# A decoder layer with experts: blocks of 128 tokens that add into the output, three buffers for the later modulation pieces, and six more early casts

**Profiler page.** The page is one execution under the profiler, slowest core; times in us unless marked ns, Lnnn a source line. Parts: engine busy times, 40 slices in busy tenths (PEclk is TensorE's granted clock), DMA queues, the critical chain, the costliest instruction groups (busy, mean ns, idle before and its releaser), DMA issues.

```text
span 3434.6 us, 42028 instructions; the slowest of 8 cores (3408.7 to 3434.6 us)
## 1 busy us (share of the span) xinstructions
PE 2496.7 (73%) x15089; PEld 1387.3 (40%) x15256; DVE 1032.8 (30%) x1856; ACT 1039.0 (30%) x1804; POOL 476.6 (14%) x641
## 2 busy tenths in 40 slices
PE   3345883577677777777489997728878989999970
PEld 1112441233323232332134443316656766767750
DVE  3422442322322323332211123442212223232324
ACT  0311212235446445644411111203323333333320
POOL 1000000100000000000001100023222332333300
PEclk8667996788888788888699998858989999999995
DMA  9854868697999999999979985378999999999979
GB/s 159 183 90 67 147 124 177 100 113 104 125 116 128 124 120 120 127 125 113 112 103 125 124 114 144 115 186 190 210 231 232 224 219 230 224 225 232 217 209 327
DMA packets 157160, 545.81 MB, mean 159 GB/s; under 512 B 47904, under 2 KB 112032, under 8 KB 127968
## 3 DMA queue, kind: packets, MB, share of 16 engines
q0 software_dynamic: 140976, 455.87, 78.6%
q1 hardware_dynamic: 14832, 78.86, 7.9%
q10 hardware_dynamic: 1152, 8.39, 0.6%
HBM read 942.58 MB, written 203.73 MB: 334 GB/s over the span
## 4 chain that ended last, share of the span: by engine, by line
PE 52%; DMA 21%; ACT 10%; DVE 6%; issue 5%; another core or an unknown queue 3%; POOL 1%; ACTq 0%; DVEq 0%; SPq 0%; POOLq 0%
PE ps L501 22%; PE ps L2080 11%; DMA big<-D_w_ada 4%; DMA big<-D_xs,big 4%; ACT big L2111 4%; DMA big<-D_w_pab 3%; PE ps L1715 3%; DMA D_y<-big 3%; PE ps L329 2%; PE ps L2094 2%; DMA big<-D_y 2%; PE ps L1461 2%; PE ps L1446 2%; DMA big<-D_w_up_e 1%
## 5 line engine op out<-in xcount | busy, mean ns | idle before, releaser
L501 PE MATMUL ps<-big 128*128 128x512 bf16 (+3 forms) x3823 | 879.9, 388 | 181.4 <-DVE big L1560 88.6
L501 PEld LDWEIGHTS ps<-big 128*128 128x128 bf16 (+2 forms) x3904 | 378.8, 101 | 655.9 <-issue 258.5
L2080 PE MATMUL ps<-big 128*128 128x256 bf16 x4992 | 566.8, 276 | 48.8 <-DVE big L2146 23.3
L2080 PEld LDWEIGHTS ps<-big 128*128 128x128 bf16 x4992 | 493.2, 99 | 125.4 <-issue 57.0
L2111 ACT ACTIVATE big<-ps,big 128x256 bf16<-128x256 bf16 x624 | 288.9, 599 | 373.4 <-PE ps L2060 370.9
L2146 DVE SCALAR_TENSOR_TENSOR big<-ps,big 128x512 f32<-128x512 f32 x312 | 224.0, 748 | 240.1 <-DMA D_y<-big 140.7
L2094 PE MATMUL ps<-big 128*128 128x512 bf16 x1209 | 275.0, 380 | 15.2 <-ACT big L2111 9.5
L2139 DVE TENSOR_TENSOR big<-ps,big 128x512 bf16<-128x512 f32 x78 | 54.0, 692 | 529.6 <-PE ps L2080 498.8
L2094 PEld LDWEIGHTS ps<-big 128*128 128x128 bf16 x1248 | 118.5, 98 | 161.1 <-issue 33.0
L1533 ACT ACTIVATE big<-ps,big 128x512 bf16<-128x512 f32 x224 | 138.5, 638 | 79.4 <-PE ps L1446 79.4
L329 PE MATMUL ps<-big 128*1 128x512 bf16 x256 | 81.6, 490 | 104.8 <-DMA big<-D_w_ada 104.5
(11 more groups left out here) (317 smaller groups left out, 2415.4 us busy)
## 6 DMA issues: line engine op xcount, KB each, us to landing
big<-D_w_ada POOLq DMA_DIRECT2D x24, 2048.0 KB, 16.0
D_bf_up<-D_w_up_e POOLq DMA_DIRECT2D x16, 2048.0 KB, 76.0
D_bf_gate<-D_w_gate_e POOLq DMA_DIRECT2D x16, 2048.0 KB, 83.4
D_bf_down<-D_w_down_e POOLq DMA_DIRECT2D x16, 2048.0 KB, 74.2
big<-D_w_gate_e POOLq DMA_DIRECT2D x16, 2048.0 KB
big<-D_bf_up POOLq DMA_DIRECT2D x16, 2048.0 KB
big<-D_w_down_e POOLq DMA_DIRECT2D x16, 2048.0 KB
big<-D_bf_gate POOLq DMA_DIRECT2D x16, 2048.0 KB
```

Of the source, the lines that this page charges most:

```text
L501: i = pe.matmul(bank(b)[0:m, 0:n], w[:, kc, m0:m0 + m], rhs[:, kc, t0:t0 + n], start=(kc == 0), stop=(kc == nk - 1))
L2080: i = pe.matmul(bank(b)[:, h * CAP:(h + 1) * CAP], w[:, kc, fc * 128:(fc + 1) * 128], xgT[s % 2][:, kc, :], start=(kc == 0), stop=(kc == K ...
```

**Starting point.**

| what | value |
|---|---|
| time, median of 3 runs | 3450.95 us (3447.53 to 3567.18) |
| the profiled execution's own time | 3436.14 us |
| its span, slowest core (core 4) | 3434.6 us |
| spans of the 8 cores | 3408.7 to 3434.6 us |
| mean granted TensorE clock, by core | 0.852 to 0.859 of full speed |
| TensorE busy, share of the span | 2496.7 us, 73% |
| VectorE, ScalarE, GpSimd busy | 1032.8, 1039.0, 476.6 us |
| moved by DMA | 545.81 MB, mean 159 GB/s |
| HBM read, written | 942.58 MB, 203.73 MB |

**Task.**

```python
cond = silu(c)
mod = cond @ w_ada + b_ada                    # 6 x 2048 numbers for each sequence
sh_a, sc_a, gt_a, sh_m, sc_m, gt_m = split(mod, 6)
h = rmsnorm(x, norm_mix_g) * (1 + sc_a) + sh_a
x = x + gt_a * hybrid_mixer(h, ...)           # attention (8 heads) and mLSTM (8 heads), merged, @ w_out
h = rmsnorm(x, norm_ffn_g) * (1 + sc_m) + sh_m
x = x + gt_m * hier_moe(h, ...)

def hier_moe(t, ...):
    g_logits = t @ w_group + b_group
    g_sel = argmax(g_logits)                  # one group of 8 experts for each token
    e_in = (t @ w_router + b_router)[g_sel]
    top_p, top_i = top_k(softmax(e_in), 2)    # two experts of that group
    weights = softmax(g_logits)[g_sel] * top_p / sum(top_p)
    for each expert e:                        # w_gate, w_up: 2048 x 512, w_down: 512 x 2048
        out += comb[:, e] * (silu(t @ w_gate_e[e]) * (t @ w_up_e[e])) @ w_down_e[e]
```

**Patch.** Four parts. The first: expert blocks hold 128 tokens in place of 256, with 15 units in place of 7, so 47 steps. Gate and up now have the tokens stationary and the weights moving, 512 columns at a time, and the activation is transposed before down; down is one step behind. The results are added by the scatter itself into the output, which already holds the middle value; `y_d`, `xmid_d` and the last pass are gone. A scatter waits until the one before it has landed. The second: the later modulation pieces go through three buffers, two of them in places that the heads use afterwards, and the gate weights and k/v work of the context stage are put in another order. The third: in the heads, attention's query normalization gets turns of its own, and the string of turns is another one. The fourth: six more expert matrices are cast to bf16, in the output projection.

```diff
-CAP = 256
-N_UNIT = 7
-NBLK = 2 * N_EXP + 2 * N_UNIT
+CAP = 128
+N_UNIT = 15
+NBLK = N_EXP + N_UNIT
...
-        wada_l = A.get(KC * 512, BF16, shape=[KC, 512])
+        wada_l = [x.rearrange("p h t -> p (h t)").rearrange("p (k n) -> p k n", n=512) for x in (oaT, hmT)] + [A.get(KC * 512, BF16, shape=[KC, 512])]
...
         def later_pool(g, n):
-            if n > 8:
-                g.wait_ge(*W("pe_adl", "mm", n - 1))
-            g.dma_start(out=wada_l.rearrange("p (a k) n -> p a (k n)", a=4), in_=w_ada[n].rearrange("p (a n) -> p a n", a=4)).then_inc(*J("wadl", n))
-            later_gate_pool(g, n - 1)
+            m = n % 3
+            if n >= 11:
+                later_gate_pool(g, n - 3)
+            if n == 10:
+                g.wait_ge(*W("pe_ada", "col", 7))
+            g.dma_start(out=wada_l[m].rearrange("p (a k) n -> p a (k n)", a=4), in_=w_ada[n].rearrange("p (a n) -> p a n", a=4)).then_inc(*J("wadl%d" % m, n))
...
-        EARLY = [i for i in range(3 * N_EXP) if i % 2]
+        EARLY = [i for i in range(3 * N_EXP) if i % 2 or i % 16 == 8]
...
+        CTX_PIECES, OWN_PIECES = {1: 8, 2: 9, 3: 10, 5: 11, 6: 12}, {1: 21, 3: 22, 5: 23}
...
         def ctx_pool(g):
-            for n in range(8, 13):
+            later_pool(g, 8)
+            later_pool(g, 9)
+            later_pool(g, 10)
+            after(g, ("v_rope", "end"), ("a_rope", "end"))
+            gate_pool(g, "gc", tab_c)
+            kv_pool(g, "kc", kv_c)
+            later_pool(g, 11)
+            ctx_head_w_pool(g, 0)
+            for n in range(12, 15):
                 later_pool(g, n)
...
         def ctx_pe(pe):
             after(pe, ("consts_b", "all"))
-            norm_pe(pe, "nc", {2: 8, 3: 9, 5: 10, 6: 11, 7: 12})
+            norm_pe(pe, "nc", CTX_PIECES)
             after(pe, ("v_nc", "hT", 7, 1))
             gate_mm_pe(pe, "gc", tab_c)
+            kv_pe(pe, "kc", kv_c)
             gate_tr_pe(pe, "gc", tab_c, False)
-            kv_pe(pe, "kc", kv_c)
...
-        TURNS = "tmtmtmttmttm" + "".join("ttt" + ("m" if j < 10 else "") for j in range(10)) + "tt"
+        TURNS = "tmtmtmtmttmttm" + "tttm" * 9 + "ttttt"
...
-                yield
-                queries(0)
-                yield
-                queries(1)
-                yield
+                for tg in range(2):
+                    queries(tg)
+                    yield
+                    query_norms(tg)
+                    yield
...
             wout_w_pool(g, 3)
+            experts_bf16_pool(g, 48, 6)
...
-                    sp.dma_start(out=xmid_d[m * 128:(m + 1) * 128, :], in_=xb[m % 2]).then_inc(*J("xmid%d" % (m % 2), m))
+                    sp.dma_start(out=out_d[m * 128:(m + 1) * 128, :], in_=xb[m % 2]).then_inc(*J("xmid%d" % (m % 2), m))
...
-            if e % 4 == 3 and e // 4 < N_UNIT:
-                steps.append(("u", e // 4))
+            if e % 2 and e // 2 >= 1:
+                steps.append(("u", e // 2 - 1))
...
         def scatter_pool(g, s):
-            for blk in range(2):
-                g.wait_ge(*W("v_moe", "y", s, blk, 3))
-                g.indirect_dma_start(out=y_d, out_offset=bass.IndirectOffsetOnAxis(ap=tabs[:, place(s, blk), 1:2], axis=0),
-                                     in_=yb[s % 2][blk], in_offset=None, bounds_check=bound["y"], oob_is_err=False).then_inc(*J("ysc%d%d" % (s % 2, blk), s))
+            if s == 0:
+                after(g, ("xmid0", 6), ("xmid1", 7))
+            g.wait_ge(*W("v_moe", "y", s, 3))
+            if s:
+                g.wait_ge(*W("ysc%d" % ((s - 1) % NY), s - 1))
+            g.indirect_dma_start(out=out_d, out_offset=bass.IndirectOffsetOnAxis(ap=tabs[:, place(s), 0:1], axis=0),
+                                 in_=yb[s % NY], in_offset=None, bounds_check=bound["x"], oob_is_err=False, compute_op=ALU.add).then_inc(*J("ysc%d" % (s % NY), s))
...
             for s in range(NS):
+                gather_pool(g, s + 4)
+                for k in [(s, "g"), (s, "u")] + ([(s - 1, "d")] if s else []):
+                    weights_pool(g, at_piece[k] + NR)
                 if s:
                     scatter_pool(g, s - 1)
-                weights_pool(g, NR + 3 * s)
-                weights_pool(g, NR + 3 * s + 1)
-                gather_pool(g, s + 3)
-                weights_pool(g, NR + 3 * s + 2)
             scatter_pool(g, NS - 1)
...
             for s in range(NS):
-                for n, k in enumerate("gu"):
-                    i0 = 3 * s + n
+                for k in "gu":
+                    i0 = at_piece[s, k]
                     w = ring[i0 % NR].rearrange("p (k n) -> p k n", n=512)
                     pe.wait_ge(*W("ring%d" % (i0 % NR), i0))
...
+                    b = take(pe)
+                    for kc in range(KC):
+                        if k == "g" and kc % 8 == 0:
+                            pe.wait_ge(*W("a_moe", "tr", s, kc // 8))
+                        i = pe.matmul(bank(b), xgT[s % 3][:, kc, :], w[:, kc, :], start=(kc == 0), stop=(kc == KC - 1))
+                    i.then_inc(*I("pe_moe", k, s))
...
+                if s:
+                    down_pe(pe, s - 1)
+                tokens_pe(pe, s + 2)
+                b = take(pe)
+                pe.wait_ge(*W("v_moe", "u", s))
+                for fc in range(4):
+                    i = pe.transpose(bank(b, BF16)[:, fc * 128:(fc + 1) * 128], sg[s % 2][:, fc * 128:(fc + 1) * 128], ident_b)
...
                 route_act(a)
                 moe_act(a)
-                final_act(a)
```

More of the change, by code:

```diff
@@ L287, in ada_end_dve @@
             v.scalar_tensor_tensor(gsc_a, modT[:, 16:32], 1.0, smallp[:, SP_GMIX:SP_GMIX + 16], ALU.add, ALU.mult).then_inc(*I("v_ada", "end"))
-        later_top = SBUF_BYTES - 4096 - 20480
+        later_top = SBUF_BYTES - 4096 - 28672
         A.top = later_top
-        wada_l = A.get(KC * 512, BF16, shape=[KC, 512])
-        rowb_l = A.get(512, F32, parts=1)
-        badab_l = A.get(512, F32, parts=1)
+        wada_l = [x.rearrange("p h t -> p (h t)").rearrange("p (k n) -> p k n", n=512) for x in (oaT, hmT)] + [A.get(KC * 512, BF16, shape=[KC, 512])]
+        rowb_l = [A.get(512, F32, parts=1) for _ in range(3)]
+        badab_l = [A.get(512, F32, parts=1) for _ in range(3)]
         cosC = A.get(T, BF16, parts=64)
@@ L345, in later_row_dve @@
             v.wait_ge(*W("pe_adl", "mm", n))
[L346 to L351, removed]
+            v.wait_ge(*W("badl%d" % (n % 3), n))
+            if 12 <= n - 3 < 20:
+                v.wait_ge(*W("pe_adl", "col", n - 3))
+            elif n >= 11:
+                v.wait_ge(*W("gt%d" % (n % 3), n - 3))
+            v.tensor_tensor(rowb_l[n % 3], bank(pe_bank["adl", n], parts=1), badab_l[n % 3], ALU.add).then_inc(*I("v_adl", "row", n))
         def later_col_dve(v, n):
@@ L527, in gate_pool @@
         def gate_pool(g, tag, t):
-            g.dma_start(out=t["wg"], in_=kview(w_in, C_I, C_I + 16)).then_inc(*J("wg", tag))
+            g.dma_start(out=wgate, in_=kview(w_in, C_I, C_I + 16)).then_inc(*J("wg", tag))
         def gate_mm_pe(pe, tag, t):
@@ L960, in own_pool @@
             after(g, ("v_mc", "st", 7, 7), ("a_mc", "sb", 7), ("pe_mc", "u", 7, 7))
+            later_pool(g, 23)
+            gate_pool(g, "go", tab_o)
             kv_pool(g, "ko", kv_o)
             g.dma_start(out=wcq, in_=kview(w_in, C_CQ, C_CQ + 512)).then_inc(*J("wcq", "all"))
[L963 to L966, removed]
             later_end_pool(g)
-            after(g, ("pe_adl", "mm", 23), ("v_adl", "row", 23), ("gt", 23))
+            after(g, ("pe_adl", "mm", 23), *GATES)
             head_pack_pool(g, 0)
@@ L1797, in build @@
                                             ("w1", 8), ("sel", 512), ("prod", 512), ("rank", 256), ("r", 16), ("q", 16), ("fit", 16),
-                                            ("in", 16), ("over", 16), ("units", 32), ("uend", 32), ("ublk", 32), ("ucmp", 224), ("eu", 7))}
+                                            ("in", 16), ("over", 16), ("units", 32), ("uend", 32), ("ublk", 32), ("ucmp", N_UNIT * 32), ("eu", N_UNIT))}
         marks = A.get(256, BF16, shape=[8, 32])
@@ L1891, in route_dve @@
             v.tensor_scalar(r["units"], cnt, float(CAP), None, ALU.is_gt).then_inc(*I(vs, "units", 1))
-            for n in (2, 3):
+            for n in range(2, 8):
                 v.wait_ge(*W(vs, "units", n - 1))
@@ L1895, in route_dve @@
             stood[vs, ("ranked",)] = count[vs]
-            v.wait_ge(*W(vs, "units", 3))
+            v.wait_ge(*W(vs, "units", 7))
             v.tensor_tensor_scan(r["uend"], r["units"], r["units"], C_ZERO, ALU.add, ALU.max).then_inc(*I(vs, "uend"))
@@ L1907, in route_dve @@
                 v.tensor_tensor(prod[:, k], sel2[:, k], r["rank"].rearrange("p (t e) -> p t e", e=32), ALU.mult).then_inc(*I(vs, "prod", "r", k))
-            for name, row, nxt in (("r", None, two_e), ("in", None, r["ublk"]), ("over", None, None)):
+            for name, row, nxt in (("r", None, one_e), ("in", None, r["ublk"]), ("over", None, None)):
```

(160 more changed lines are left out.)

135 lines of the change are left out of this document (54 added, 81 removed).

**Forecast.** It took transfers to set the expert stage's pace, TensorE a close second. Expert stage -40 us, modulation 65 us and heads perhaps 20 us taken back: -125 us from 3451, so 3325 us, range 3225 to 3425.

**After the run.** Change in run time: +3.8%.

| | before | after |
|---|---|---|
| time, median | 3449.24 us (3442.47 to 3567.18, 4 runs) | 3576.64 us (3571.10 to 3585.85, 4 runs) |
| ratio after / before | | 1.0379, 95% interval 1.0347 to 1.0410 |
| profiled span of the slowest core | 3434.6 us (core 4) | 3584.3 us (core 6) |

A forecast was written before the change was run, and what follows sets the result against it.

The forecast's parts named there:

- three more used units, 19 MB landed, at 224 GB/s +85 us: Expert stage: more experts overflow blocks of 128 rows than of 256, so extra unit weights are loaded, +85 us.
- The transfers set the pace of the expert stage: Expert stage: transfers bound it, DMA share 0.99 and 0.93 at 222 to 224 GB/s, TensorE a close second.
- The closing pass: End of the expert stage: removing the 84 us pass without a matmul, some 15 us left, gives -70 us.
- The queue should run 8% faster once TensorE is out of the way: Expert stage: transfers run about 8% faster than 224 GB/s over 1000 us; with six casts fewer, -90 us.
- The term of -90 us: Expert stage: the joint gain from a queue about 8% faster over 1000 us and six casts fewer.
- The add in memory: Expert stage's scatter: reads and writes 16.8 MB in place of writing it, partly paid, some +35 us.
- The chain of scatters: Expert stage, way to no gain or worse: 4 us more in each of 47 steps; slower by over 2%, 0.08.
- Its total of 3570 us: Whole kernel, if things go badly: 3326 + 188 for chained scatters + 55 for five more units instead of three.
- Modulation and heads: Early stages: three buffers and reordered gates take back 65 us; query normalization's own turn and new order perhaps 20 us.
- the six casts ahead of the experts: Output projection: counted only as a gain, six f32 reads of 4 MB becoming 2 MB, within the -90 us.

**Why the prediction was wrong.**

The forecast was 3325 us, faster; the kernel took 3577 us against 3449 us, slower by 3.8%.

**The main cause: the overflow units' weights.** With 128 places for an expert instead of 256, more experts overflow, and each used unit loads the expert's three matrices once more, as f32. Before, every core used one unit. After, core 6 uses seven and core 4 two. With no unit's weights fetched, the changed kernel took 3341.9 us instead of 3577, and its cores, which had ended up to 179 us apart, ended within 31 us. With all seven units fetched in the kernel before, six more than it needs, it took 3687.7 us instead of 3454.2. Both ways a unit costs 37 to 39 us (core by core in the first, in the time in the second).

**The failed step of the prediction** is the term "three more used units, 19 MB landed, at 224 GB/s +85 us". The direction was right, and both factors were too small. The number of units is six more on the slowest core, not three: the time is that of the worst core, and one number was guessed for a quantity that the routing decides core by core. The price is 37 to 39 us, not 28. The likely reason is that a unit's weights are all f32 in memory, by their size 12.6 MB read for 6.3 MB landed, whereas the 224 GB/s was the landed rate of a mix in which half of the matrices were already bf16. A run bears this out: without the six casts the expert stage, which then reads six more matrices as f32 with as many bytes landed, took 35 to 49 us longer, 6 to 8 us for each of them, so 17 to 24 us of a unit's price. As an estimate, 12.6 MB in 37 to 39 us is 322 to 340 GB/s read. Six times 37 to 39 is 222 to 234 us: 137 to 149 us more than predicted.

The Trainium skill, HBM Reference, Specifications (TRN2), gives about 358 GB/s for a core when both cores of a pair stream. The estimate of 322 to 340 GB/s for this case, where all cores stream, lies 5 to 10% below it.

**"The transfers set the pace of the expert stage": right.** The DMA share stayed at 0.99 with TensorE half idle. **The closing pass: right.** The time from TensorE's last product to the end fell from 95 to 10 us on core 6 (-70 us predicted).

**"The queue should run 8% faster once TensorE is out of the way": wrong.** With TensorE busy 341 of 700 us instead of 647, the landed rate of core 6 from 2500 to 3200 us went from 226 to 203 GB/s at a DMA share of 0.99 in both. That pair alone proves little, since the kernel after also adds in memory and reads more f32. But with a plain scatter and the same seven units it was 216 GB/s, against 214 in the kernel before with all seven units loaded and TensorE 77% busy, though the mix of matrices in the stretch isn't quite the same; and core 4, with only two units, had 232 with the plain scatter against 226 before, 3% more, with fewer of its other matrices read as f32. The lower clock of TensorE (0.74 of full, in place of 0.97) cost nothing visible, since it waited for weights. The term of -90 us also covers the six matrices that the stage no longer reads as f32, and its sum isn't shown: 12 MB at 224 GB/s and 8% of 1000 us would give about -130.

**The add in memory: right in kind, too small.** The prediction had +35 us; a plain scatter to a separate buffer saved 66 us (3510.4 us instead of 3577).

**The chain of scatters: wrongly feared.** The prediction's way to a slower kernel had each scatter, waiting for the one before, add 4 us to each of 47 steps. Its total of 3570 us came close to the measured time by luck, by another sum: taking the wait away from the plain scatter gained nothing (3543 us against 3510), though GpSimd had spent 609 us in it. Only its other part, more used units than three, was right: it had five, and there were six.

**Modulation and heads: right, and more than predicted.** TensorE's wait for modulation pieces fell from 104.8 to 31.3 us and the heads began 82 us earlier (65 predicted); the projections began 110 us earlier, so 28 us came from the heads (20 predicted). The last piece of w_out was issued only 77 us earlier: what took back the other 33 us was not looked into.

**A step missing from the sum: the six casts ahead of the experts.** They were counted only as a gain, less to read in the expert stage. They bring that gain, 35 to 49 us, but they delay the first expert weights by 98 us. Without them the kernel is about 60 us faster (ratio to before 1.018 in place of 1.038). TensorE waits 96 us in the output projection for the router's weights, queued behind them. With that load moved ahead of them nothing was won that is clear of the noise (3572.8 us), because a tile of x in another queue was then 96 us late.

Together, on core 6: its first expert weights are issued 26 us later than before, since the casts' 98 us and the unexplained 33 us more than eat the early gain of 110 us. Its expert stage, from there to the end, grew from 1192 to 1333 us, by 141 us. That is -85 for the closing pass, +224 for six units at 37.3 us, +65 for the add, -44 for the casts, and some -20 us that are left for everything else, the faster queue included. The times of the slowest core, 3449 and 3577 us, differ by less than 26 + 141, since core 6 was 17 us short of the slowest before, and since the profiled execution before lies 13 us below its median and the one after 9 us above. The sum adds single effects, so it is an estimate.

The Trainium skill, DMA: Bandwidth & Descriptors, says under "Issuing engines are not separate DMA queues" that transfers started by different engines run on the same 16 DMA engines and interleave; the 96 us that VectorE waited for a tile from SyncE's queue beside casts from GpSimd's agree with it.

**What to carry to other kernels.**

Where the DMA share is full, price a change by the bytes that it reads, at the rate of the dearest kind (here f32 read and cast), and by the worst core's data: a smaller block is paid for with the weights of whatever overflows it. A long wait at the head of the chain that ended last, here 549 us for scatters, is only a cause if the transfers behind it would run faster without it; look at the DMA share beside it before believing it. A gain in an early stage counts only when it arrives at the end, so follow the first and last issue of each stage's transfers through both traces.

**What the runs showed of the hardware.**

- A row index out of bounds leaves a packet under 512 B and lands nothing: a unit of three matrices has 1,536 of them. A unit whose indices are all out of bounds costs 37 to 39 us less than a used one. What it costs by itself no run shows.
- The scatter that adds took GpSimd 1.64 us to issue in the mean (76.9 us for 47), the plain one 1.03 us (48.3 us for 47). The add cost 66 us over 47 scatters; its extra read of 16.8 MB would take 52 us at the 322 GB/s worked out above, an estimate.
- Beside six casts of 2 MB each in memory, loads of 1 MB in another engine's queue took up to 62.1 us to land, and 75.6 us with the router's weights moved ahead of the casts. Without the six casts the longest took 26.1 us, in the kernel before 12.4; the medians are 7.7 to 9.6 us.
- The profile's HBM line is the same, 1014.35 MB read, with and without the units' weights, while the landed bytes of core 6 differ by 44 MB, and 942.58 MB in the kernel before with one unit and with seven: it doesn't notice skipped rows, and was no help in finding the cause.
